# Index scores and sparse attention on 64-row halves of the TensorE array, with keys stored twice and no zeros between

## What was changed

The keys are stored with each head's 64 features on both halves of the partitions, with no zeros. A head's score product then takes 64 partitions of queries and keys, and the two heads of a pair alternate, one on each half of the array's rows, writing different banks. The halo's queries hold zeros in the other head's rows already, so one product on the doubled keys takes the place of two on padded ones. The values of a pair alternate over the two column halves. In the sparse stage the halo's item comes first, and its values go by key head: 8 columns each, 4 products of 8 key tiles instead of 8. The index scores use four pairs of banks instead of three. The stores of the keys on ScalarE and VectorE become one 128-partition copy instead of two 64-partition ones, and six of GpSimd's memsets go.

```diff
-            for half in range(2):
-                other = slice(64 - 64 * half, 128 - 64 * half)
-                for g in range(2):
-                    pool.memset(k.ak_pad[other, 2 * g + half, :], 0.0).then_inc(blank, 1)
...
-                    for half in range(2):
-                        rows = slice(64 * half, 64 * half + 64)
-                        nc.scalar.activation(k.ak_pad[rows, half::2, tok], bk[rows, 0:2, :], ACT.Copy).then_inc(by_act, 1)
+                    nc.scalar.activation(k.akT[:, :, tok], bk[:, 0:2, :], ACT.Copy).then_inc(by_act, 1)
...
-                for half in range(2):
-                    rows = slice(64 * half, 64 * half + 64)
-                    V.tensor_copy(k.ik_pad[rows, half, tok], bank[rows, 0:P]).then_inc(by_dve, 1)
+                V.tensor_copy(k.ikT[:, tok], bank[:, 0:P]).then_inc(by_dve, 1)
...
+            def head_pair(g):
+                if g == 1:
+                    pe.wait_ge(halo_sum, 2)
+                elif g > 1:
+                    pe.wait_ge(relu, 2 * g - 2)
+                for cols in halves:
+                    for h in (2 * g, 2 * g + 1):
+                        rows = slice(64 * (h % 2), 64 * (h % 2) + 64)
+                        ins = nc.tensor.matmul(pair(h)[:, cols], k.iqT[rows, g, HALO:OWN], k.ikT[rows, cols], start=True, stop=True)
+                        if cols.start:
+                            ins.then_inc(mm, 1)
             for cols in halves:
-                for c in range(2):
-                    ins = nc.tensor.matmul(halo[:, cols], k.iqz[:, :], k.ik_pad[:, c, cols], start=(c == 0), stop=(c == 1))
+                ins = nc.tensor.matmul(halo[:, cols], k.iqz[:, :], k.ikT[:, cols], start=True, stop=True)
...
             # sparse attention, TensorE
+            def scores_of(g):
+                if g:
+                    pe.wait_ge(logit, 2 * g)
+                for cols in halves:
+                    for h in (2 * g, 2 * g + 1):
+                        ins = nc.tensor.matmul(scores(h)[:, cols], k.aqT[rows(h), g, own_t], k.akT[rows(h), g // 2, cols], start=True, stop=True)
...
+            def values(g):
+                pe.wait_ge(stored, 4 * g + 4)
+                for j in range(NT):
+                    for h in (2 * g, 2 * g + 1):
+                        ins = nc.tensor.matmul(k.banks[rows(h), 6, g * P:(g + 1) * P], value(g // 2, j), ET[g % 2][:, h % 2, j, :],
+                                               start=(j == 0), stop=(j == NT - 1))
...
+            for cols in halves:
+                for g in range(2):
+                    ins = nc.tensor.matmul(halo_scores[:, cols], k.aqz[:, g, :], k.akT[:, g, cols], start=(g == 0), stop=(g == 1))
+            scores_of(0)
             for j in range(4):
                 gate_product_pe(nc, k, pe, 12 + j, mm)
-            for n in range(N):
-                att.turn_pe(pe, n)
-                if n + 2 < N:
-                    att.scores_pe(pe, n + 2)
-                if n:
-                    att.values_pe(pe, n - 1)
+            for j in range(NT):
+                ins = nc.tensor.transpose(k.banks[:, 4, 16 * j:16 * j + 16], E16[:, j * P:(j + 1) * P], k.ident[0:16, 0:16])
+            scores_of(1)
+            for g in range(2):
+                for half in range(2):
+                    out = k.banks[64 * half:64 * half + 64, 7, 8 * g:8 * g + 8]
+                    for j in range(NT):
+                        ins = nc.tensor.matmul(out, value(g, j), ET16[:, j, 8 * g:8 * g + 8], start=(j == 0), stop=(j == NT - 1))
+            for g in range(4):
+                turn(2 * g)
+                turn(2 * g + 1)
+                if g < 2:
+                    scores_of(g + 2)
+                if g:
+                    values(g - 1)
+            values(3)
```

More of the change, by code:

```diff
@@ L1899, in stage_keys_and_queries @@
     kv = k.kv
-    k.ak_pad, k.ik_pad = p("sparse_keys_padded", [P, 4, T], 87), p("index_keys_padded", [P, 2, T], 103)
+    k.akT, k.ikT = p("sparse_keys_twice", [P, 2, T], 87), p("index_keys_twice", [P, T], 103)
     k.ckvT, k.kr_pad = p("ckvT", [P, T], 111), p("rope_keys_padded", [P, T], 115)
@@ L1940, in _ @@
             pool.memset(k.kr_pad[:, :], 0.0).then_inc(blank, 1)
-            pool.wait_ge(blank, 1)
-            for half in range(2):
-                other = slice(64 - 64 * half, 128 - 64 * half)
-                for g in range(2):
-                    pool.memset(k.ak_pad[other, 2 * g + half, :], 0.0).then_inc(blank, 1)
-                    pool.wait_ge(blank, 3 * half + g + 2)
-                pool.memset(k.ik_pad[other, half, :], 0.0).then_inc(blank, 1)
-                pool.wait_ge(blank, 3 * half + 4)
         @block.scalar
@@ L1982, in store_keys @@
                     act.wait_ge(turned, 2 * i + 1)
-                    for half in range(2):
-                        rows = slice(64 * half, 64 * half + 64)
-                        nc.scalar.activation(k.ak_pad[rows, half::2, tok], bk[rows, 0:2, :], ACT.Copy).then_inc(by_act, 1)
-            act.wait_ge(blank, 7)
+                    nc.scalar.activation(k.akT[:, :, tok], bk[:, 0:2, :], ACT.Copy).then_inc(by_act, 1)
             store_keys(range(4))
@@ L2036, in turn_keys @@
                     if i >= 2:
-                        pe.wait_ge(by_act, 2 * (i - 1))
-                        pe.wait_ge(by_dve, 4 * (i - 1))
+                        pe.wait_ge(by_act, i - 1)
+                        pe.wait_ge(by_dve, 3 * (i - 1))
                     for g in range(2):
@@ L2155, in _ @@
             V.memset(k.small[:, 79:80], 0.0).then_inc(sums, 1)
-            dve.wait_ge(blank, 7)
+            dve.wait_ge(blank, 1)
             for i in range(NT):
@@ L2188, in stage_index_scores @@
     mm, relu, acc, halo_mm, halo_relu, halo_sum = (s(n) for n in ("product", "relu", "sum", "halo", "halo_relu", "halo_sum"))
-    pair = lambda n: k.banks[:, 2 * (n % 3):2 * (n % 3) + 2, :].rearrange("p b c -> p (b c)")
+    pair = lambda n: k.banks[:, 2 * (n % 4):2 * (n % 4) + 2, :].rearrange("p b c -> p (b c)")
     halo_all = k.banks[:, 6:8, :].rearrange("p b c -> p (b c)")
@@ L2205, in _ @@
         def _(pe):
+            def head_pair(g):
[9 more added lines that the diff above has]
+                            ins.then_inc(mm, 1)
             for cols in halves:
-                for c in range(2):
-                    ins = nc.tensor.matmul(halo[:, cols], k.iqz[:, :], k.ik_pad[:, c, cols], start=(c == 0), stop=(c == 1))
+                ins = nc.tensor.matmul(halo[:, cols], k.iqz[:, :], k.ikT[:, cols], start=True, stop=True)
             ins.then_inc(halo_mm, 1)
[L2210 to L2220, removed]
+            head_pair(0)
+            pe.wait_ge(halo_relu, 1)
+            for cols in halves:
+                ins = nc.tensor.matmul(halo_all[:, cols], k.head_sum[:, :], R16[:, cols], start=True, stop=True)
+            ins.then_inc(halo_sum, 1)
+            for g in range(1, 4):
+                head_pair(g)
         @block.vector
@@ L2503, in stage_sparse_attention @@
 def stage_sparse_attention(nc, k):
-    k.oaT = k.place("sparse_oT", [P, 4, OWN], 216.5)
-    own_t, halo_t = slice(HALO, OWN), slice(0, HALO)
-    gated, out_st, mm, st = k.sem("gates_done"), k.sem("sparse_out_stored"), k.sem("gate_product"), k.sem("gate_stored")
-    k.w.freed[k.c_gate[3]] = (mm, 4)
[L2510 to L2523, removed]
+    p, V = k.place, nc.vector
@@ new lines, in stage_sparse_attention @@
+    k.oaT = p("sparse_oT", [P, 4, OWN], 216.5)
+    L, E = p("sparse_logits", [P, 2, T], 160), [p(f"sparse_probs_{c}", [P, 2, T], kb) for c, kb in enumerate((168, 111))]
+    ET = [p(f"sparse_probsT_{c}", [P, 2, NT, P], kb) for c, kb in enumerate((176, 144))]
+    L16, E16, ET16 = p("sparse_halo_logits", [16, T], 200), p("sparse_halo_probs", [16, T], 204), p("sparse_halo_probsT", [P, NT, 16], 59)
+    low, tot, inv = (p(f"sparse_{n}", [P, 9], 58 + 0.125 * c) for c, n in enumerate(("minus_max", "total", "inverse")))
@@ new lines, in stage_sparse_attention @@
+    own_t, halo_t = slice(HALO, OWN), slice(0, HALO)
+    s = lambda n: k.sem("sparse_" + n)
+    gated, out_st, mm, st = s("gates_done"), s("out_stored"), s("gate_product"), s("gate_stored")
+    scored, logit, prob, inverted, share = s("scores"), s("logits"), s("probs"), s("inverse"), s("shares")
+    turned, stored, pv = s("turned"), s("turned_stored"), s("values")
+    halo = {n: s("halo_" + n) for n in ("scores", "logits", "probs", "inverse", "shares", "turned", "stored", "values")}
+    k.w.freed[k.c_gate[3]] = (mm, 4)
@@ L2524, in stage_sparse_attention @@
+    halves = [slice(c * W512, (c + 1) * W512) for c in range(2)]
+    rows = lambda h: slice(64 * (h % 2), 64 * (h % 2) + 64)
+    scores = lambda h: k.banks[:, 2 * (h % 2):2 * (h % 2) + 2, :].rearrange("p b c -> p (b c)")
+    halo_scores = k.banks[0:16, 4:6, :].rearrange("p b c -> p (b c)")
+    value = lambda g, j: k.kv[:, j, P + g * 64:P + g * 64 + 64]
+    probs = lambda h: E[(h // 2) % 2][:, h % 2, :]
     with nc.Block() as block:
```

(120 more changed lines are left out.)

## What the kernel has to compute

```python
def one_block(args):
    qb, qib, wib, posb = args
    dots = jnp.einsum('bqhd,bsd->bqhs', qib, ki, preferred_element_type=jnp.float32)
    iscore = jnp.einsum('bqh,bqhs->bqs', wib.astype(jnp.float32), jax.nn.relu(dots))
    causal = pos[:, None, :] <= posb[:, :, None]
    iscore = jnp.where(causal, iscore, -jnp.inf)
    _, idx = lax.top_k(iscore, topk)
    ksel = k[bidx, idx]
    vsel = v[bidx, idx]
    valid = pos[bidx, idx] <= posb[:, :, None]
    qg = qb.reshape(b, Q_BLOCK, A_KV_HEADS, group, A_HEAD_DIM)
    sc = jnp.einsum('bqgrd,bqkgd->bqgrk', qg, ksel, preferred_element_type=jnp.float32) * scale
    sc = jnp.where(valid[:, :, None, None, :], sc, -jnp.inf)
    p = jax.nn.softmax(sc, axis=-1)
    o = jnp.einsum('bqgrk,bqkgd->bqgrd', p.astype(v.dtype), vsel)
```

## Baseline

| | before |
|---|---|
| median of 3 runs | 1203.58 us (1190.49 to 1205.39) |
| the profiled execution | 1214.44 us, span of its slowest core 1212.7 us |
| busy in the span | PE 1079.8 us, DVE 567.3 us, ACT 432.7 us |
| 764 to 815 us (end of keys and queries) | PE busy 36.90, DVE 28.98, ACT 14.11; granted clock 0.65 |
| 815 to 850 us (index scores) | PE busy 31.46, DVE 13.88, ACT 12.39; clock 0.68 |
| 850 to 966 us (selection, latent attention) | PE busy 96.75, DVE 92.54, ACT 62.70; clock 0.78 |
| 966 to 1032 us (sparse attention) | PE busy 62.54, DVE 19.90, ACT 24.43; clock 0.91 |
| one addition of a head's index scores (DVE, 128x1024) | 1.285 us, 8 of them, the last starts at 846.1 us |

### Profiler output for the unedited kernel

The page is one execution under the profiler, slowest core; times in us unless marked ns, Lnnn a source line. Parts: engine busy times, 40 slices in busy tenths (PEclk is TensorE's granted clock), DMA queues, the critical chain, the costliest instruction groups (busy, mean ns, idle before and its releaser), DMA issues. The chain is left out here.

```text
span 1212.7 us, 16643 instructions; the slowest of 8 cores (1179.9 to 1212.7 us)
## 1 busy us (share of the span) xinstructions
PE 1079.8 (89%) x6584; PEld 878.5 (72%) x6584; DVE 567.3 (47%) x1136; ACT 432.7 (36%) x912; POOL 91.6 (8%) x164
## 2 busy tenths in 40 slices
PE   3689999997999998999799999779998599689997
PEld 2558789986899887965578888653576467689963
DVE  0613347453133836257737754464678842223311
ACT  2522443463422446246512322133566243023310
POOL 2000030000003000020032121100000000001100
PEclk8899989997998998999999999767788698789999
DMA  8800100011100003153031105600011110478861
GB/s 273 286 1 16 55 1 1 1 71 69 49 22 1 1 1 111 64 157 134 8 100 36 37 2 170 200 15 0 1 70 70 70 71 1 134 285 289 300 249 65
DMA packets 13844, 105.74 MB, mean 87 GB/s; under 512 B 4219, under 2 KB 4843, under 8 KB 8007
## 3 DMA queue, kind: packets, MB, share of 16 engines
q1 hardware_dynamic: 10022, 103.05, 25.1%
q10 hardware_dynamic: 3680, 1.61, 0.6%
q0 software_dynamic: 64, 0.02, 0.0%
HBM read 102.97 MB, written 0.64 MB: 85 GB/s over the span
## 5 line engine op out<-in xcount | busy, mean ns | idle before, releaser
L320 PE MATMUL banks<-chunk_hi,h_hi_at 128*128 128x256 f32 (+1 forms) x384 | 118.7, 309 | 3.6 <-DVE chunk_lo L427 2.6
L321 PE MATMUL banks<-chunk_lo,h_hi_at 128*128 128x256 f32 (+1 forms) x384 | 117.0, 305 | 0.0
L322 PE MATMUL banks<-chunk_hi,h_lo 128*128 128x256 f32 (+1 forms) x384 | 116.9, 304 | 0.0
L320 PE MATMUL banks<-h_hi_at,chunk_hi 128*128 128x512 f32 x224 | 91.4, 408 | 10.5 <-DVE chunk_lo L427 8.4
L322 PE MATMUL banks<-h_hi_at,chunk_lo 128*128 128x512 f32 x224 | 89.2, 398 | 0.0
L321 PE MATMUL banks<-h_lo,chunk_hi 128*128 128x512 f32 x224 | 89.2, 398 | 0.0
L2720 PE MATMUL banks<-ffn_inT,weights_at 128*128 128x130 f32 x704 | 81.6, 280 | 4.8 <-PEq L2590 4.8
L2720 PEld LDWEIGHTS banks<-ffn_inT,weights_at 128*128 128x128 f32 x704 | 81.5, 195 | 5.0 <-issue 5.0
L320 PEld LDWEIGHTS banks<-chunk_hi,h_hi_at 128*128 128x128 f32 x384 | 75.1, 196 | 8.4 <-DVE chunk_lo L427 3.0
L321 PEld LDWEIGHTS banks<-chunk_lo,h_hi_at 128*128 128x128 f32 x384 | 75.1, 195 | 2.5
L322 PEld LDWEIGHTS banks<-chunk_hi,h_lo 128*128 128x128 f32 x384 | 75.0, 195 | 2.5
(11 more groups left out here) (464 smaller groups left out, 2162.2 us busy)
## 6 DMA issues: line engine op xcount, KB each, us to landing
weights_at<-in_chunk_up SPq DMA_DIRECT2D x11, 2048.0 KB, 9.1
ada_weights<-in_chunk_ada SPq DMA_DIRECT2D x4, 2048.0 KB, 26.0
weights_at<-in_chunk_out SPq DMA_DIRECT2D x4, 2048.0 KB, 13.1
weights_at<-in_chunk_gate SPq DMA_DIRECT2D x4, 2048.0 KB, 8.1
weights_at<-in_chunk_down SPq DMA_DIRECT2D x4, 2048.0 KB, 8.4
x_tiles<-in_x SPq DMA_DIRECT2D x4, 1024.0 KB, 26.4
ada_gate_weights<-in_chunk_ada SPq DMA_DIRECT2D x2, 2048.0 KB, 15.8
x_ring<-in_x SPq DMA_DIRECT2D x8, 512.0 KB, 4.2
```

The costliest lines, as they stand in the source:

```text
L320: nc.tensor.matmul(out, a_hi, b_hi, start=start, stop=False)
L321: nc.tensor.matmul(out, a_hi, b_lo, start=False, stop=False)
L322: return nc.tensor.matmul(out, a_lo, b_hi, start=False, stop=stop)
```

## A guess before measuring

TensorE was taken to bound the sparse and index stages. Savings of 17 (sparse), 9 (index) and 1 (key stores) made 27 us; less 2 for the clock, 1203.6 - 25 = 1178 us, between 1166 and 1192.

## Timing with the edit

Run time went down by 1.6%.

The changed kernel takes 1186.11 us (median of 17 runs, 1172.74 to 1301.12), against 1205.39 us for the kernel before in the same sessions (17 runs). The ratio is 0.9844, with a 95% interval of 0.980 to 0.9888: some 19 us less, by the interval 13.5 to 24 us. That is 1.6% and so within 2%, to which the prediction gave a chance of 0.38, against 0.58 for more than 2%. Both kernels have executions in which the cores of one die show a lower granted clock and the time is some per cent longer; ratios and means here leave them out.

A forecast was written before the change was run, and what follows sets the result against it.

The forecast's parts named there:

- 17 for the sparse stage: Sparse stage: savings on own and halo scores and values total 20.7 us, less 4 us of new waits, keeping 17.
- TensorE sets the pace of the sparse stage, and heads on two array halves overlap: Sparse stage: TensorE busy 62.54 of 66 us; overlapping records to cost 0.31 us for scores, 0.076 for values.
- own scores: Sparse stage: 32 own score records fall from 16.7 to 9.9 us, saving 6.8 us.
- own values: Sparse stage: 128 own value records fall from 15.7 to 9.7 us, saving 6.0 us.
- The halo's work halves: Halo products halve: sparse scores save 3.5 us, sparse values 8.8 to 4.4 us, index product 6.57 to 3.3 us.
- The new waits of the pairs: Sparse stage: second turns wait for ScalarE's stores, last values follow the last store directly; 4 us taken off the saving.
- Index scores: Index stage: halo product halves, 28 head records fall from 16.30 to about 9 us; stage ends some 9 us earlier.
- VectorE's additions would set the pace: Index stage: a chain of 8 VectorE additions of 1.285 us (10.3 us) paces it, beginning some 4 us earlier.
- Key stores: Keys stage: 8 fewer small copies on each of two engines save an estimated 1 us on the path.
- The clock gives a little back: Index and sparse stages: shorter busy stretches could leave more work at the low clock level, costing perhaps 2 us.
- The way to the slower side: Halves do not overlap, pairs add waits, sparse and feed-forward stages clock lower: near 1215 us; no separate chance given.

## Looking back

### Why the prediction was right in the main and wrong in its sizes

The kernel became faster by 19 us (ratio 0.9844, 0.980 to 0.9888), where 25 us and a time of 1178 us were forecast; 1186.11 us lies in the range of 1166 to 1192. The main cause of the gain is that TensorE, which set the pace of the sparse attention, is busy 44 us there instead of 62.5: pairs of heads overlap on the two halves of the array, and the halo takes fewer matmuls. That stage fell by 12 us, from 65.4 to 53.3. The index scores gave 3.6 us, the key stores 3.3. Two terms were too large by 5 us each (17 for the sparse stage, 9 for the index scores), the keys' was too small by 2.3: that the sum of 25 came out 6 us off and not more is in part luck.

- **TensorE sets the pace of the sparse stage, and heads on two array halves overlap: right.** With both heads' score products put on the same 64 rows, a pair's 8 records took 3.70 us at full clock, where they take 1.99 us on two halves, and the stage got 10.6 us longer, 6.8 of them by these four pairs at full clock and the rest mostly by a lower one. The Trainium skill, page "TensorE: Matmul & The Clock Gate", section "Part 3: Packing small matmuls — row/col tiling", says that matmuls on different tiles of the array run concurrently; the traces agree (1.99 against 3.70 us). Busy time of the own scores fell from 16.9 to 9.8 us on one core (6.8 forecast, 7.1 measured), that of the own values from 15.7 to 7.6 (6.0 forecast, 8.1 measured).
- **The prediction did not see that alternating is needed only for the values.** With the pairs' heads one after the other, values cost 12.7 us, but scores 10.1, and the stage got only 3.9 us longer. A score pair is four records and four, a value pair sixteen and sixteen. The starts in that trace show four records of each head overlapping in a value pair as well (32 records in 28 steps of 0.109 us, where alternating ones take 16), so the length of the runs is enough to tell the two apart; runs of other lengths were not tried.
- **The halo's work halves: right, but too small for its values and too large for its scores.** Values 8.7 to 3.3 us (4.4 forecast, 5.4 measured). Scores 7.0 to 5.5 (3.5 forecast, 1.5 measured): they now stand first in the stage, where the granted clock was 0.60; before they ran late, at 1.00, and the first own scores stood there, at 0.66. With the halo's matmuls as many as before, the stage got 7.8 us longer and the index stage 3.3.
- **The new waits of the pairs, taken as 4 us so that 17 are kept of the sparse stage, are one of the two steps that failed most.** The stage kept 12. Busy time fell by 18.5 us and not 20.7 (the four terms measured gave 22.1, but the transposes took 1.3 us more, and different groups of matmuls overlapped one another less), and TensorE's idle time rose by 6.0 us, from 2.8 to 8.8. Most of that is one order: ScalarE's program had the exponentials of the next pair ahead of the stores of turned probabilities that TensorE waited for. With those stores moved ahead, the stage took 48.2 us, 17 us less than before, as forecast. The wait cost more than its own length, since after 3.29 us of idling the next scores ran at a clock of 0.53 and took 3.67 us; with the wait at 0.34 us they ran at 1.00 and took 1.99.
- **Index scores, 9 us forecast, 3.6 us measured on cores at the high clock and 6 to 7 on the others: the other step that failed most.** That VectorE's additions would set the pace was right. The term was taken from the slowest core, where 28 records took 16.30 us. On a core at the high clock the same 28 took 12.29 us, 1.76 per head, and VectorE's additions follow each other every 1.37: little was to be had before VectorE set the pace. And the additions begin 1.6 us earlier there, not 4.
- **Key stores, 1 us forecast, 3.3 measured.** One 128-partition copy takes as long as one of 64 partitions (0.29 us on VectorE, 0.38 on ScalarE), so the doubled copies were pure cost, and VectorE worked without a pause from the last four tiles of keys to the end of the stage. Putting the two copies and the memsets back cost 3.3 us.
- **The clock gives a little back (2 us forecast): seen in one place, not sized for the whole.** Behind the long wait of the sparse stage a pair of scores lost 1.7 us to it, as said. The mean granted clock fell from 0.94 to 0.84 in the index stage and from 0.92 to 0.89 in the sparse one on cores at the high clock, but these means count idle time, of which there is now more. The selection, whose code is untouched, took 108.6 us before and 108.1 after on such cores, and 116.6 to 118.9 before and 117.6 to 117.9 after on the others. The metric takes the slowest of eight cores, mostly one with a lowered clock, and such cores gained as well: 28.6 to 29.9 us became 22.2 to 23.3 in the index stage.
- **The way to the slower side (no overlap, lower clock) did not come.** What each part costs when it alone is put back does not add up to the stage's gain: 10.6 us for the scores' overlap, 3.9 for most of the values' and 7.8 for the halo's matmuls make 22.3, where the stage gained 12. Of the 10.6, only 6.8 are the overlap at full clock, and the order in pairs, with its waits, stays in all three kernels; with the values' and the halo's parts put back together the stage was as long as before (65.2 us) with 5.0 us more idle time.

### What to carry to other kernels

Price a small item by its number of matmuls, not by its rows: the halo's 2 rows of 130 cost as much TensorE time in the sparse stage as a third of the rest (15.7 us of 62.6), and merging columns and dropping the zero half was worth 7.8 us of the stage. When heads are grouped in pairs, go through every engine's program and put what the bottleneck waits for ahead of what only the next pair needs; here that order alone was worth 5.1 us of the stage, more than alternating the values (3.9), though it is not shown for the whole kernel. Read a stage from cores at both clock levels before sizing it, since the slowest core can show a TensorE bound that the others have not (28 records took 16.30 us there and 12.29 on another core).

### What the runs showed of the hardware that was not expected

- Four 512-column records on rows 0 to 63, then four on rows 64 to 127, took 1.99 us, as long as alternating ones; eight on the same rows took 3.70 us.
- Sixteen 128-column records on one half of the columns, then sixteen on the other, took 3.33 us, 1.97 when they alternated: the last four of the first run and the first four of the second started in between each other, the other twenty-four one by one.
- TensorE was busy without a gap for 20.84 us with 64-row products on one half, and the granted clock stayed at 0.50 (1.2 GHz) throughout. In the stretch ahead it had stood idle for 1.32 us, and it had been at 1.00 before that. The kernel before ran 128-row products in the same place at a mean clock of 0.94.
- A 128-partition copy of 128 columns took 0.29 us on VectorE, one of 64 partitions 0.29 us.
